# Expert stage: the weighted sum of value rows shared by TensorE and VectorE, four slots in turn

## The chip, the cores and the metric

The kernel runs on one core of a Trainium2 chip. The metric is the device time of one launch in microseconds. The three timed runs before the change took 6592.56, 6595.84 and 6596.48 us; the median is 6595.84 us.

## The reference

A two-layer backbone over 512 latent and 256 context tokens of width 1024. Layer 0 mixes tokens by a bidirectional RWKV-7 scan, layer 1 by chunked gated linear attention; each is followed by PEER, an expert retrieval, and only PEER is touched:

```
q = (xb @ wq).reshape(128, 8, 2, 128)                    # 8 heads, two half queries
s = einsum("thpc,hpnc->thpn", q, sub_keys)               # 128 keys for each half
sv, si = top_k(s, 16); top_s, top_pos = top_k(all 16 x 16 sums of the two halves, 16)
gate = softmax(top_s)                                    # 8 x 16 = 128 experts for each token
ue = take(u, idx); ve = take(v, idx)                     # rows of 1024 fp32 out of 16384
act = gelu(einsum("thkd,td->thk", ue, xb))
out = einsum("thk,thkd->td", gate * act, ve)
```

For every token 128 experts are drawn, each a row of u and a row of v. Layer 0 does this for 768 tokens, layer 1 for 512. All data is fp32.

## The kernel before

PEER is the function `peer`, called once a layer. It goes through tiles of 128 tokens (one token per partition), six in layer 0 and four in layer 1. A tile has 128 slots, slot j being the j-th chosen expert of every token. The tables u and v lie side by side in memory, so one gather of GpSimd (L2086) brings for one slot 128 rows of 8 KB, 1 MB, into one of the RING = 10 ring buffers; its first 1024 columns are the u row, its last 1024 the v row.

On VectorE (`vector_step`), step j does the dot product of slot j (L2307: multiply by h, sum over 1024 columns, into `dots[:, j]`), then two operations of the selection for the tile that follows (`select_vector`, from step FIRST_SIDE = 18 on, 173 in all), and then, for slot o = j - LAG with LAG = 6, the weighted sum L2321: acc = acc + w[o] * v row. Every fourth slot the weights of four slots are made first (L2318, gelu times gate). ScalarE (`scalar_step`) does the gelu of four dots at a time (L2167) and moves the selection's products out of PSUM (L2145, L2150). TensorE does nothing in this stage but the selection's queries (L2122, 16 groups of 8 matmuls a tile) and key scores (L2127), and does them at a tile's start as its partners allow. SyncE loads x, hT and h and stores the tile.

Each engine runs its program in order. GpSimd's `pool_step` issues gather j when the sum of slot j - 10 has been counted in `summed`, which frees that ring buffer, and issues the first ten gathers of the next tile in the same way at a tile's end, as soon as the first quarter of its experts is chosen. VectorE waits at dot j for `gathered[j % 10]`. At the end of a tile VectorE multiplies acc by the output gate (L2327), adds x (L2330), clears acc (L2333), normalises the next tile's gates and starts on its dots. The last tile of each layer has no tile behind it and runs without a selection. Of ten tiles, eight select.

Of the kernel before, what the change touches and what calls it, by code (L numbers as in the profile page):

```python
# [1997 lines left out]
def peer(nc, t, k, layer, mod, h_tok, h_feat, xs, tiles, wq, keys, iota):  # L1998
# [10 lines left out]
    LAG = 6  # L2009
    FIRST_SIDE = 18  # L2010
# [4 lines left out]
    with ExitStack() as held:  # L2015
# [39 lines left out]
        with stage(nc, "ix_ready", "ga_ready", "h_in", "x_in", "ag_in", "dotted", "bent", "weighed", "summed", "finished", "stored",  # L2055
                   "hT_in", "q_mm", "q_moved", "s_mm", "s_moved", "topped", "did", "expd", "selected", "chose", "passed"
                   ) as (block, ix_ready, ga_ready, h_in, x_in, ag_in, dotted, bent, weighed, summed, finished, stored,
# [36 lines left out]

            def pool_step(pool, i, n, m, n_seg):

                pool.wait_ge(ix_ready, n + 1)
                for j in range(RING, SLOTS):
                    pool.wait_ge(summed, n * (SLOTS + 1) + j - RING + 2)
                    pass_waits(pool, passed)  # L2100
                    gather(pool, j, ix)
                if m is not None:
                    pool.wait_ge(selected, m * BLOCKS + 1)
                    for j in sorted(range(RING), key=lambda j: (j - SLOTS) % RING):
                        pool.wait_ge(summed, n * (SLOTS + 1) + SLOTS - RING + (j - SLOTS) % RING + 2)
# [8 lines left out]
            def select_tensor(pe, m):  # L2114
                pe.wait_ge(hT_in, m * 16 + 16)
                if not first(m):
                    pe.wait_ge(q_moved, m * BLOCKS)
                    pe.wait_ge(s_moved, m * BLOCKS)
                for b in range(BLOCKS):
                    for g in range(QB * b, QB * b + QB):  # L2120
                        for c in range(KD):
                            last = pe.matmul(pq[:, g, :], wq[:, c, g * P:(g + 1) * P], hT[:, c, :],  # L2122
                                             start=(c == 0), stop=(c == KD - 1))
                    last.then_inc(q_mm, 1)
                    pe.wait_ge(q_moved, m * BLOCKS + b + 1)
                    for g in range(QB * b, QB * b + QB):
                        last = pe.matmul(pc[:, g, :], qT[b % 2][:, g % QB, :], keys[:, g, :], start=True, stop=True)  # L2127
                    last.then_inc(s_mm, 1)

            def tensor_step(pe, i, n, m, n_seg):  # L2130
                if m is not None:
                    select_tensor(pe, m)
# [4 lines left out]


            def select_scalar(sc, m):
                for b in range(BLOCKS):  # L2140
# [4 lines left out]
                    sc.activation(qT[b % 2][:, :, :], pq[:, gs, :], ACT.Copy).then_inc(q_moved, 1)  # L2145
# [16 lines left out]
            def scalar_step(sc, i, n, m, n_seg):  # L2162
                side = iter(()) if m is None else select_scalar(sc, m)
                for g in range(SLOTS // GROUP):
# [3 lines left out]
                    if g % 5 == 3 and g < 20:  # L2168
                        next(side, None)
# [268 lines left out]
```

## Time and profile before

| | |
|---|---|
| median of three runs | 6595.84 us |
| the profiled execution | 6593.84 us |
| its span | 6592.0 us |
| VectorE busy | 4779.5 us, 73% |
| TensorE busy | 2361.9 us, 36% |
| GpSimd busy | 1569.1 us, 24% |
| ScalarE busy | 699.0 us, 11% |
| gathers (queue q0) | 1342.26 MB, 54.9% of 16 engines' span |

The span runs from the first to the last instruction; the profiled execution's own time is 1.8 us longer. Busy time is that of an engine's own instructions; "idle before" in a group is the time that the engine stood still ahead of them, with the instruction that ended it. The stage in question covers slices 11 to 25 and 31 to 40 of the forty. A stretch of the table of stretches gives busy time and count of each engine, the granted clock of TensorE as a share of full speed, the share of the DMA engines that were busy, and what they moved in GB/s.

### The profile page before, as it was taken

How to read it: one execution, taken by the hardware profiler on the slowest of the kernel's cores; microseconds unless marked ns; L12 is line 12 of the kernel's file. 1: busy time of each engine (PE TensorE's matmuls, PEld its weight loads, DVE VectorE, ACT ScalarE, POOL GpSimd, SP SyncE). 2: the span in 40 equal slices, each digit the busy share in tenths (PEclk: the TensorE clock that was granted, in tenths of full speed). 3: DMA queues.
4: the chain of work that ended last, by engine and by line, in shares of the span. 5: the costliest groups of instructions: out<-in, count | busy, mean ns of one | idle time of the engine just before them, and what ended most of it. 6: DMA issues, size and time to landing. Idle time of an engine off the chain costs nothing. (4 is left out here: it accounts for less than half of the span.)

```text
span 6592.0 us, 78520 instructions
## 1 busy us (share of the span) xinstructions
PE 2361.9 (36%) x27728; PEld 1722.2 (26%) x27728; DVE 4779.5 (73%) x8587; ACT 699.0 (11%) x1519; POOL 1569.1 (24%) x1404
## 2 busy tenths in 40 slices
PE   9698888876510110201001000488463102010000
PEld 1245887874310110201001000246233102010000
DVE  0325555544499899998989999662327989989988
ACT  0103333320100000000000000114110000000000
POOL 0000000000023334333333344000002333333443
PEclk9799999998755555655555555688686556555555
DMA  7434222248579999999999999523735999999998
GB/s 310 144 109 141 66 75 75 61 108 249 195 282 337 357 334 353 347 339 357 335 352 343 348 383 387 179 71 122 281 140 222 335 359 337 338 354 336 362 382 327
DMA packets 551924, 1735.52 MB, mean 263 GB/s; under 512 B 70722, under 2 KB 338418, under 8 KB 382068
## 3 DMA queue, kind: packets, MB, share of 16 engines
q0 software_dynamic: 184320, 1342.26, 54.9%
q1 hardware_dynamic: 311412, 345.23, 15.7%
q10 hardware_dynamic: 55808, 43.10, 2.0%
q8 instruction: 218, 3.57, 0.2%
q14 instruction: 166, 1.36, 0.1%
HBM read 1607.63 MB, written 122.88 MB: 263 GB/s over the span
## 5 line engine op out<-in xcount | busy, mean ns | idle before, releaser
L2086 POOL DMA_INDIRECT pe_ring<-in_experts,pe_ix x1180 | 1404.6, 1190 | 2324.4 <-DVE pe_acc L2321 2290.3
L2307 DVE CUSTOM_DVE_ANT_0 pe_junk<-pe_ring,pe_h 128x1024 f32<-128x1024 f32 x1280 | 1563.9, 1222 | 170.2 <-DMA pe_ring<-in_experts,pe_ix 141.8
L2321 DVE SCALAR_TENSOR_TENSOR pe_acc<-pe_ring,pe_w,pe_acc 128x1024 f32<-128x1024 f32 x1280 | 1637.4, 1279 | 36.4 <-DVE pe_w L2318 0.9
L2122 PE MATMUL pe_pq<-pe_hT,pe_wq 128*128 128x128 f32 x2560 | 341.8, 302 | 1192.2 <-DMA pe_hT<-scratch_h_feat 1192.2
L2122 PEld LDWEIGHTS pe_pq<-pe_hT,pe_wq 128*128 128x128 f32 x2560 | 340.0, 219 | 1194.9 <-issue 1156.2
L2127 PE MATMUL pe_pc<-pe_keys,pe_qT 128*128 128x128 f32 x320 | 75.7, 410 | 1406.6 <-ACT pe_qT L2145 1406.6
L2167 ACT ACTIVATE pe_ge<-pe_dots 128x4 f32<-128x4 f32 x320 | 65.7, 205 | 3630.9 <-DVE pe_dots L2307 3630.9
L2127 PEld LDWEIGHTS pe_pc<-pe_keys,pe_qT 128*128 128x128 f32 x320 | 64.7, 300 | 1414.2 <-ACT pe_qT L2145 1414.2
L2086 POOL DMA_INDIRECT pe_ring<-in_experts,pe_chosen x100 | 109.1, 1091 | 1316.9 <-DVE pe_chosen L2266 1243.3
L898 POOL COPY rk_value<-rk_raw 128x256 f32<-128x256 f32 x24 | 9.6, 400 | 1042.2 <-POOLq L62 601.8
L635 PE MATMUL pj_ps<-pj_w,pj_xm 128*128 128x512 f32 x512 | 219.9, 592 | 0.0
L400 PE MATMUL norm_mix1ps<-ident,norm_mix1h 128*128 128x128 f32 x48 | 11.8, 427 | 554.1 <-DVE norm_mix1h L386 554.1
L935 DVE TENSOR_TENSOR rk_run<-rk_run,rk_ps 128x256 f32<-128x256 f32 x240 | 101.0, 421 | 115.8 <-PE rk_ps L1051 114.7
L259 PE MATMUL mod_ps<-ada_w,cond_act 128*2 128x512 f32 x384 | 166.7, 597 | 16.1 <-DMA ada_b<-in_ada_b 16.1
L1037 PE MATMUL rk_ps<-rk_power 64*64 64x64 f32 x3072 | 171.9, 218 | 0.0
L400 PEld LDWEIGHTS norm_mix1ps<-ident,norm_mix1h 128*128 128x128 f32 x48 | 9.4, 223 | 556.3 <-DVE norm_mix1h L386 541.2
L1051 PE MATMUL rk_ps<-rk_run,rk_power 64*64 64x64 f32 x3840 | 149.1, 218 | 3.6
L973 ACT ACTIVATE rk_power<-rk_ps 128x512 f32<-128x512 f32 (+1 forms) x240 | 133.1, 555 | 141.8 <-PE rk_ps L1041 120.5
L1037 PEld LDWEIGHTS rk_ps<-rk_power 64*64 64x64 f32 x3072 | 141.6, 135 | 0.0
L1041 PE MATMUL rk_ps<-rk_power 64*64 64x64 f32 x2304 | 141.6, 218 | 0.0
L1051 PEld LDWEIGHTS rk_ps<-rk_run,rk_power 64*64 64x64 f32 x3840 | 130.6, 135 | 6.2 <-issue 6.2
L267 DVE TENSOR_TENSOR mod_o<-mod_ps,ada_b 2x512 f32<-2x512 f32 x24 | 16.3, 677 | 159.9 <-PE mod_ps L259 159.9
(301 smaller groups left out, 5184.1 us busy)
## 6 DMA issues: line engine op xcount, KB each, us to landing
ada_w<-in_ada_w SPq DMA_DIRECT2D x24, 2048.0 KB
rk_raw<-scratch_parts SPq DMA_DIRECT2D x48, 512.0 KB, 4.8
scratch_parts<-pj_o SPq DMA_DIRECT2D x42, 512.0 KB, 3.7
pe_ring<-in_experts,pe_ix POOLq DMA_INDIRECT x1180, 6.3
pe_wq<-in_peer_wq SPq DMA_DIRECT2D x16, 1024.0 KB, 13.5
scratch_mb<-rk_mbo SPq DMA_DIRECT2D x48, 256.0 KB, 2.8
scratch_kv<-gh_kvo SPq DMA_DIRECT2D x12, 1024.0 KB, 5.5
rs_map<-scratch_mb SPq DMA_DIRECT2D x22, 512.0 KB, 9.2
```

The source lines that it names most:

```text
L259: last = pe.matmul(ps[i][:, :], act[:, c, :], w[i][:, c, :], start=(c == 0), stop=(c == KD - 1))
L635: last = pe.matmul(ps[n % OB][:, cols], x[:, c, i * P:(i + 1) * P], full_w[m % 2][:, c, cols], start=(c == 0), stop=(c == KD - 1))
L935: dve.tensor_tensor(run[:, us, :], run[:, us, :], by_unit(RUN[g], C), ALU.add).then_inc(run_added, 1)
L973: sc.activation(powers[(j + 1) % 2][:, 4 * g:4 * g + 4, 0:w // C, :].rearrange("p u a n -> p u (a n)"), by_unit(POWER[g], w), ACT.Copy).th ...
L1037: last = pe.matmul(POWER[g][rows, o:o + C], turned_power[rows, :], powers[j % 2][rows, u, 0, :], start=True, stop=True)
L1041: last = pe.matmul(POWER[g][rows, o + C:o + 2 * C], powers[j % 2][rows, u, 0, :], turned_power[rows, :], start=True, stop=True)
L1051: last = pe.matmul(by_unit(RUN[g], C)[rows, u % 4, :], powers[j % 2][rows, u, 0, :], run[rows, u, :], start=True, stop=True)
L2086: pool.indirect_dma_start(ring[j % RING][:, :], None, table, bass.IndirectOffsetOnAxis(ap=index[:, j:j + 1], axis=0)).then_inc(gathered[j ...
L2122: last = pe.matmul(pq[:, g, :], wq[:, c, g * P:(g + 1) * P], hT[:, c, :], start=(c == 0), stop=(c == KD - 1))
L2127: last = pe.matmul(pc[:, g, :], qT[b % 2][:, g % QB, :], keys[:, g, :], start=True, stop=True)
L2307: dve.tensor_tensor_reduce(junk[:, :], ring[j % RING][:, 0:D], h[:, :], 1.0, 0.0, ALU.mult, ALU.add, dots[:, j:j + 1]).then_inc(dotted, 1)
L2321: dve.scalar_tensor_tensor(acc[:, :], ring[o % RING][:, D:2 * D], w[:, o:o + 1], acc[:, :], ALU.mult, ALU.add).then_inc(summed, 1)
```

## The change

The 128 slots are dealt out in groups of four: slots 0 to 3, 8 to 11 and so on to TensorE (`on_pe`), 4 to 7, 12 to 15 and so on to VectorE (`on_dve`). For a slot of its half, ScalarE writes a 128x128 diagonal matrix with the slot's weights (the identity scaled by w per partition), one of DIAGS = 8 buffers; TensorE multiplies it with the v row in two halves of 512 columns and accumulates over the tile's 64 slots in two PSUM banks (`sums`). At the tile's end VectorE adds the two halves to acc. The weights w are now made by ScalarE, one slot at a time. TensorE's queries and key scores are placed between its slots (after slots 2, 22, 42, 62 and 8, 28, 48, 68), with two PSUM banks each in place of whole tensors, and ScalarE takes its steps of them one by one. A ring buffer is freed by TensorE's `summed` or by VectorE's `added`, by the slot's half. LAG goes from 6 to 8, FIRST_SIDE from 18 to 24. RING stays 10.

```diff
@@ -2006,8 +2006,14 @@
 
     n = f"pe{layer}_"
     GROUP = 4
-    LAG = 6
-    FIRST_SIDE = 18
+    FIRST_SIDE = 24
+    DIAGS = 8
+    LAG = 8
+    on_pe = [o for o in range(SLOTS) if o // GROUP % 2 == 0]
+    on_dve = [o for o in range(SLOTS) if o // GROUP % 2 == 1]
+    N_PE, N_DVE = len(on_pe), len(on_dve)
+    QUERY_AT, SCORE_AT = (2, 22, 42, 62), (8, 28, 48, 68)
+    ident = k["ident"]
     BLOCKS, HB = 4, PH // 4
     QB = 2 * HB
     gathered = k["gathered"]
...
+        spread_w = [sb(f"spread{r}", [P, P]) for r in range(DIAGS)]
+        pq = [held.enter_context(nc.psum_tensor(n + f"pq{b}", [P, QB, P], F32)) for b in range(2)]
+        pc = [held.enter_context(nc.psum_tensor(n + f"pc{b}", [P, QB, NK], F32)) for b in range(2)]
+        sums = [held.enter_context(nc.psum_tensor(n + f"sum{b}", [P, 512], F32)) for b in range(2)]
...
+            def wait_free(pool, n, o):
+                if o in on_pe:
+                    pool.wait_ge(summed, n * N_PE + on_pe.index(o) + 1)
+                else:
+                    pool.wait_ge(added, n * (N_DVE + 1) + on_dve.index(o) + 2)
...
                 pool.wait_ge(ix_ready, n + 1)
                 for j in range(RING, SLOTS):
-                    pool.wait_ge(summed, n * (SLOTS + 1) + j - RING + 2)
+                    wait_free(pool, n, j - RING)
                     pass_waits(pool, passed)
                     gather(pool, j, ix)
                 if m is not None:
...
+            def queries(pe, m, b):
+                if b == 0:
+                    pe.wait_ge(hT_in, m * 16 + 16)
+                if b >= 2 or not first(m):
+                    pe.wait_ge(q_moved, m * BLOCKS + b - 1)
+                for g in range(QB):
+                    for c in range(KD):
+                        last = pe.matmul(pq[b % 2][:, g, :], wq[:, c, (QB * b + g) * P:(QB * b + g + 1) * P], hT[:, c, :],
+                                         start=(c == 0), stop=(c == KD - 1))
+                last.then_inc(q_mm, 1)
+
...
             def tensor_step(pe, i, n, m, n_seg):
-                if m is not None:
-                    select_tensor(pe, m)
+                for o in range(SLOTS):
+                    if o in on_pe:
+                        at = on_pe.index(o)
+                        pe.wait_ge(spread, n * N_PE + at + 1)
+                        for half in range(2):
+                            last = pe.matmul(sums[half][:, :], spread_w[at % DIAGS][:, :],
+                                             ring[o % RING][:, D + half * 512:D + half * 512 + 512],
+                                             start=(at == 0), stop=(at == N_PE - 1))
+                        last.then_inc(summed, 1)
+                    if m is not None and o in QUERY_AT:
+                        queries(pe, m, QUERY_AT.index(o))
+                    if m is not None and o in SCORE_AT:
+                        key_scores(pe, m, SCORE_AT.index(o))
...
+                sc.wait_ge(ga_ready, n + 1)
                 for g in range(SLOTS // GROUP):
                     cols = slice(g * GROUP, (g + 1) * GROUP)
                     sc.wait_ge(dotted, n * SLOTS + (g + 1) * GROUP)
                     sc.activation(ge[:, cols], dots[:, cols], ACT.Gelu).then_inc(bent, 1)
-                    if g % 5 == 3 and g < 20:
-                        next(side, None)
+                    sc.wait_ge(bent, n * (SLOTS // GROUP) + g + 1)
+                    for o in range(g * GROUP, (g + 1) * GROUP):
+                        sc.activation(w[:, o:o + 1], ga[:, o:o + 1], ACT.Copy, scale=ge[:, o:o + 1]).then_inc(weighed, 1)
+                    sc.wait_ge(weighed, n * SLOTS + (g + 1) * GROUP)
+                    for o in range(g * GROUP, (g + 1) * GROUP):
+                        if o in on_dve:
+                            continue
+                        at = on_pe.index(o)
+                        if at >= DIAGS:
+                            sc.wait_ge(summed, n * N_PE + at - DIAGS + 1)
+                        sc.activation(spread_w[at % DIAGS][:, :], ident[:, :], ACT.Copy, scale=w[:, o:o + 1]).then_inc(spread, 1)
+                    if g % 5 in (1, 3) and g < 20:
                         next(side, None)
...
                     o = j - LAG
-                    if o >= 0:
-                        if o % GROUP == 0:
-                            cols = slice(o, o + GROUP)
-                            g = o // GROUP + 1
-                            dve.wait_ge(bent, n * (SLOTS // GROUP) + g)
-                            dve.tensor_tensor(w[:, cols], ge[:, cols], ga[:, cols], ALU.mult).then_inc(weighed, 1)
-                            dve.wait_ge(weighed, n * (SLOTS // GROUP) + g)
-                        dve.wait_ge(summed, n * (SLOTS + 1) + o + 1)
+                    if o in on_dve:
+                        at = on_dve.index(o)
+                        dve.wait_ge(weighed, n * SLOTS + o + 1)
+                        dve.wait_ge(added, n * (N_DVE + 1) + at + 1)
                         dve.scalar_tensor_tensor(acc[:, :], ring[o % RING][:, D:2 * D], w[:, o:o + 1], acc[:, :],
-                                                 ALU.mult, ALU.add).then_inc(summed, 1)
+                                                 ALU.mult, ALU.add).then_inc(added, 1)
                 for _ in side:
                     pass
-                dve.wait_ge(summed, (n + 1) * (SLOTS + 1))
                 dve.wait_ge(ag_in, 16 * (n_seg + 1))
+                dve.wait_ge(summed, (n + 1) * N_PE)
+                dve.wait_ge(added, (n + 1) * (N_DVE + 1))
+                for half in range(2):
+                    cols = slice(half * 512, half * 512 + 512)
+                    dve.tensor_tensor(acc[:, cols], sums[half][:, :], acc[:, cols], ALU.add).then_inc(finished, 1)
+                dve.wait_ge(finished, n * 4 + 2)
                 dve.tensor_tensor(acc[:, :], acc[:, :], ag[:, :], ALU.mult).then_inc(finished, 1)
-                dve.wait_ge(finished, n * 2 + 1)
+                dve.wait_ge(finished, n * 4 + 3)
                 dve.wait_ge(x_in, n * 16 + 16)
                 dve.tensor_tensor(x[:, :], x[:, :], acc[:, :], ALU.add).then_inc(finished, 1)
                 if m is not None:
-                    dve.wait_ge(finished, n * 2 + 2)
-                    dve.memset(acc[:, :], 0.0).then_inc(summed, 1)
+                    dve.wait_ge(finished, n * 4 + 4)
+                    dve.memset(acc[:, :], 0.0).then_inc(added, 1)
                     normalise(dve, m)
```

`key_scores` holds the old key-score matmuls of one block, waits for q_moved of its block and, from block 2 on or in later tiles, for s_moved of two blocks before; `tensor_first` calls queries and key_scores for the four blocks. SyncE's wait for `finished` counts 4 in place of 2 a tile.

## Rows read from the trace of the kernel before

**Rows 1.** The page: busy time by engine, and DMA in 40 slices.

```profile
PE 2361.9 (36%) x27728; PEld 1722.2 (26%) x27728; DVE 4779.5 (73%) x8587; ACT 699.0 (11%) x1519; POOL 1569.1 (24%) x1404
...
DMA  7434222248579999999999999523735999999998
```

**Rows 2.** Table of stretches: selecting tile, two last tiles, sum of six selecting.

```profile
2240.00:2625.00 385.00, 43.35 (x288) 42.33 (x288) 363.81 (x673) 14.01 (x43) 149.95 (x126) 0.55 0.94 342
...
3812.00:4157.00 345.00, 0.00 (x0) 0.00 (x0) 314.58 (x420) 6.57 (x32) 149.56 (x118) 0.50 0.94 374
6212.00:6566.00 354.00, 0.00 (x0) 0.00 (x0) 314.73 (x417) 6.57 (x32) 150.82 (x118) 0.50 0.94 365
...
sum 2311.00, PE 245.01 PEld 239.00 DVE 2189.74 ACT 84.28 POOL 886.35; mean PE 40.83 PEld 39.83 DVE 364.96 ACT 14.05 POOL 147.72
```

**Rows 3.** Waits: a selecting tile (2240 to 2625), a last tile (3812 to 4157).

```profile
POOL pe_ring L2086 <- DVE pe_acc L2321: 239.5, 118, 20.4
...
DVE pe_junk L2307 <- DMA pe_ring<-in_experts,pe_ix: 21.5, 27, 1.9
```

**Rows 4.** Line 2307 within the selecting tile 2240 to 2625.

```profile
L2307 DVE CUSTOM_DVE_ANT_0 pe_junk<-pe_ring,pe_h x128: 1217/1220/1277, 2240.2 to 2615.6; 128x1024 f32<-128x1024 f32 x128
...
  DMA pe_ring<-in_experts,pe_ix: 11.7, 14
```

**Rows 5.** Timeline: start us, us, engine line op, out<-in; [idle before <-releaser].

```profile
1853.92 0.16 DVE L2318 TENSOR_TENSOR pe_w<-pe_ge,pe_ga 128x4 f32<-128x4 f32 x1
1854.22 1.28 DVE L2321 SCALAR_TENSOR_TENSOR pe_acc<-pe_ring,pe_w,pe_acc 128x1024 f32<-128x1024 f32 x1
1855.42 1.22 DVE L2307 CUSTOM_DVE_ANT_0 pe_junk<-pe_ring,pe_h 128x1024 f32<-128x1024 f32 x1
1856.32 1.13 POOL L2086 DMA_INDIRECT pe_ring<-in_experts,pe_ix  x1 [49.70 <-DVE pe_acc L2321]
...
1856.56 1.28 DVE L2321 SCALAR_TENSOR_TENSOR pe_acc<-pe_ring,pe_w,pe_acc 128x1024 f32<-128x1024 f32 x1
...
1857.76 1.22 DVE L2307 CUSTOM_DVE_ANT_0 pe_junk<-pe_ring,pe_h 128x1024 f32<-128x1024 f32 x1
```

**Rows 6.** DMA view of 2745:2800, 1792:1826, 4100:4146 (median us to landing); line 2086's landings.

```profile
pe_ring<-in_experts,pe_ix POOLq DMA_INDIRECT x19, 5.7
...
pe_ring<-in_experts,pe_chosen POOLq DMA_INDIRECT x10, 12.7
...
DMA packets 2584, 18.78 MB, mean 408 GB/s; under 512 B 292, under 2 KB 292, under 8 KB 292
...
DMA to landing us min/median/max: 5.4/6.6/20.0
```

**Rows 7.** The page's groups: xcount | busy us, mean ns of one | idle before.

```profile
L2086 POOL DMA_INDIRECT pe_ring<-in_experts,pe_ix x1180 | 1404.6, 1190 | 2324.4 <-DVE pe_acc L2321 2290.3
...
L2167 ACT ACTIVATE pe_ge<-pe_dots 128x4 f32<-128x4 f32 x320 | 65.7, 205 | 3630.9 <-DVE pe_dots L2307 3630.9
...
L267 DVE TENSOR_TENSOR mod_o<-mod_ps,ada_b 2x512 f32<-2x512 f32 x24 | 16.3, 677 | 159.9 <-PE mod_ps L259 159.9
```

**Rows 8.** TensorE groups by shape, and a burst of queries in the timeline.

```profile
L635 PE MATMUL pj_ps<-pj_w,pj_xm 128*128 128x512 f32 x512 | 219.9, 592 | 0.0
...
L1680 PE MATMUL gh_ps<-gh_la,masks 128*128 128x512 f32 x24 | 17.0, 849 | 4.1 <-ACT gh_de L1723 4.1
...
2003.65 8.51 PE L2122 MATMUL pe_pq<-pe_hT,pe_wq 128*128 128x128 f32 x64
```

**Rows 9.** ScalarE groups by shape: a 128x128 activation.

```profile
L2155 ACT ACTIVATE pe_prob<-pe_prob 128x128 f32<-128x128 f32 x10 | 3.1, 309 | 75.1 <-DVE pe_prob L2271 75.1
```

**Rows 10.** Timeline: the turn from one tile to the next.

```profile
2624.83 1.28 DVE L2321 SCALAR_TENSOR_TENSOR pe_acc<-pe_ring,pe_w,pe_acc 128x1024 f32<-128x1024 f32 x1
2626.15 1.22 DVE L2327 TENSOR_TENSOR pe_acc<-pe_acc,pe_ag 128x1024 f32<-128x1024 f32 x1
...
2631.30 1.23 DVE L2307 CUSTOM_DVE_ANT_0 pe_junk<-pe_ring,pe_h 128x1024 f32<-128x1024 f32 x1 [0.34 <-DVE pe_ga L2295]
```

More of the change, by code:

```diff
@@ L2053, in all_tiles @@
             step(eng, hi - 1, hi - 1 - lo, None, n_seg)
-        with stage(nc, "ix_ready", "ga_ready", "h_in", "x_in", "ag_in", "dotted", "bent", "weighed", "summed", "finished", "stored",
+        with stage(nc, "ix_ready", "ga_ready", "h_in", "x_in", "ag_in", "dotted", "bent", "weighed", "spread", "summed", "added", "finished", "stored",
                    "hT_in", "q_mm", "q_moved", "s_mm", "s_moved", "topped", "did", "expd", "selected", "chose", "passed"
-                   ) as (block, ix_ready, ga_ready, h_in, x_in, ag_in, dotted, bent, weighed, summed, finished, stored,
+                   ) as (block, ix_ready, ga_ready, h_in, x_in, ag_in, dotted, bent, weighed, spread, summed, added, finished, stored,
                          hT_in, q_mm, q_moved, s_mm, s_moved, topped, dve_did, expd, selected, chose, passed):
@@ L2104, in pool_step @@
                     for j in sorted(range(RING), key=lambda j: (j - SLOTS) % RING):
-                        pool.wait_ge(summed, n * (SLOTS + 1) + SLOTS - RING + (j - SLOTS) % RING + 2)
+                        wait_free(pool, n, SLOTS - RING + (j - SLOTS) % RING)
                         pass_waits(pool, passed)
@@ L2111, in _ @@
                 all_tiles(pool, gather_first, pool_step)
[L2114 to L2118, printed above, removed]
-                for b in range(BLOCKS):
[L2120 to L2128, printed above, removed]
@@ new lines, in key_scores, with tensor_first @@
+            def key_scores(pe, m, b):
+                pe.wait_ge(q_moved, m * BLOCKS + b + 1)
+                if b >= 2 or not first(m):
+                    pe.wait_ge(s_moved, m * BLOCKS + b - 1)
+                for g in range(QB):
+                    last = pe.matmul(pc[b % 2][:, g, :], qT[b % 2][:, g, :], keys[:, QB * b + g, :], start=True, stop=True)
+                last.then_inc(s_mm, 1)
+            def tensor_first(pe):
+                for b in range(BLOCKS):
+                    queries(pe, 0, b)
+                    key_scores(pe, 0, b)
@@ L2144, in select_scalar @@
                         sc.wait_ge(s_mm, m * BLOCKS + b - 1)
-                    sc.activation(qT[b % 2][:, :, :], pq[:, gs, :], ACT.Copy).then_inc(q_moved, 1)
+                    sc.activation(qT[b % 2][:, :, :], pq[b % 2][:, :, :], ACT.Copy).then_inc(q_moved, 1)
                     yield
@@ L2331, in vector_step @@
                 if m is not None:
[L2332 to L2333 removed]
+                    dve.wait_ge(finished, n * 4 + 4)
+                    dve.memset(acc[:, :], 0.0).then_inc(added, 1)
                     normalise(dve, m)
```

10 lines of the change are left out of this document (3 added, 7 removed).

## Prediction

> **What bounds the kernel now.** The page's busy line and DMA line come first [rows 1]: VectorE is busy 73% of the span, and through the two expert stages (slices 14 to 24 and 32 to 40) the DMA engines stand at 9 tenths. Both look full, so the stretches have to be told apart. The table of stretches [rows 2] cuts out single tiles of 128 tokens, from the first dot product to the end of the last weighted sum. A tile that also selects the experts of the next tile takes 385 us (2311 us for six of them, and the one shown), DMA moving 342 GB/s; the last tile of each layer selects nothing and takes 345 and 354 us, at 374 and 365 GB/s. The waits [rows 3] separate the two: in the selecting tile VectorE waits 11.7 us for gathers [rows 4], so its own work is the bound; in the last tiles it waits 21.5 us and the gathers are close behind. GpSimd waits 239.5 us of a tile for VectorE's L2321: a gather leaves only when the weighted sum has freed its ring buffer. That last wait costs nothing today, and it is what the change touches.
>
> One step of VectorE without selection is a dot product and a weighted sum, 1857.76 - 1855.42 = 2.34 us [rows 5]. 128 dots span 375.4 us [rows 4]; take off the 11.7 us of waiting, six steps of 1.22 us without a sum [rows 4], 121 of 2.34 us and 30 weight products of 0.3 us (1854.22 - 1853.92): 64.3 us are left for 87 steps (173 selection operations, two to a step), c = 0.75 us a step.
>
> The time that a buffer takes to come round: the sum that starts at 1854.22 ends when VectorE moves on at 1855.42, GpSimd issues at 1856.32, 0.9 us later [rows 5]. From issue to landing a gather takes 5.7 us (median) where few are under way, 5.4 at the least, 12.7 in a burst of ten [rows 6]. So 0.9 + 5.7 = 6.6 us, and I take 6.7 for VectorE's own wake. Today gather j+10 leaves after sum j, that is after dot j+6, and dot j+10 is three steps away: 3 x 2.34 = 7.0 us, just enough.
>
> **The change, part by part.**
> *Work taken off VectorE.* 64 of 128 sums go (64 x 1.20 = 77 us a tile) and 32 weight products (5 us). If VectorE stayed the bound, this would be the gain.
>
> *LAG 6 to 8.* The ring still has 10 buffers. Sum j now follows dot j+8, so gather j+10 leaves with one step of VectorE (dot j+9) left before dot j+10 wants it. One step is 3.1 us, the way round 6.7. GpSimd issues in order, so this holds for the half of the buffers that VectorE frees, and TensorE's half waits behind them. With slots counted modulo 8 (0 to 3 TensorE, 4 to 7 VectorE), gathers 14 to 17 leave one by one after sums 4 to 7 (steps 12 to 15), and 18 to 21, long free, follow 17 in a burst (1.2 us each on GpSimd [rows 7], under DMA's pace). In the burst DMA's pace counts: 1.05 MB at 408 GB/s is 2.57 us in a dense stretch [rows 6], at a whole last tile's 374 GB/s 2.8 us; I take 2.6 and keep 2.8 for the range. A period of 8 slots, with S = 2.34 + c, by two chains:
> - sum 4 done, step 13 (S), wait 6.7 to dot 15, S, wait 6.7 to dot 17, three more landings (7.8) to dot 20, S to the next sum 4: 28.2 + 3c.
> - sum 4 done, wait 6.7 to dot 14, S, wait 6.7 to dot 16, four landings (10.4) to dot 20, S: 28.5 + 2c.
> The longer decides: 28.5 us without selection, 30.45 with. Today's periods are 8 x 3.09 = 24.7 and 8 x 2.7 = 21.6 us. The 77 us of saved sums become waiting.
>
> One rule speaks for less. The row says 5.7 us from issue to landing. The Trainium skill (DMA: Bandwidth & Descriptors, Anatomy of one DMA) gives about 2.0 us plus bytes over 436 GB/s, an estimate of 4.4 us here. By it the sum below would come out some 380 us lower. The median of 19 gathers in this trace, and the minimum of 1280, stand above it, so I keep 5.7.
>
> *Start of a tile.* The ring is refilled late: gathers 8 and 9 of the next tile leave after steps 126 and 127, buffers 0 to 7 behind them, 2.6 us apart, so that buffer 3 lands 17.0 us after step 127. VectorE gets there after four sums (5.2), 1.35 us of additions, the turn of 2631.30 - 2626.15 = 5.2 us [rows 10] and three dots (3.8), 15.5 us: dot 3 waits 1.5 us. Then the first sums are TensorE's. A 128x512 fp32 matmul is two records of 0.43 us at the upper clock level, and the nearest row below it has 0.71 a record [rows 8]; a slot is two matmuls, so 1.7 to 3.4 us, and I take 3.4, since GpSimd stays idle between. ScalarE comes before it: gelu 0.2, four weights at 0.2, a spread at 0.31 [rows 7, 9], 1.5 us to the first matmul. Slots 0, 1, 2 are summed at 11.4, 14.8 and 18.2 us. Then 64 records of queries, 8.5 us [rows 8], stand ahead of slot 3: 30 us, gather 13 at 31, dot 13 at 36.5 us. Without queries, 28.5.
>
> *The rest of the tile.* From dot 13 to dot 125 are 14 periods. Selection covers steps 24 to 110, 10.9 of them: 10.9 x 30.45 + 3.1 x 28.5 = 420.3 us; 14 x 28.5 = 399 without. From dot 125: S (2.34), 6.7, dot and sum 127 (2.34), four sums left at 1.3: 16.6 us. So a selecting tile is 36.5 + 420.3 + 16.6 = 473.4 us against 385, a last tile 28.5 + 399 + 16.6 = 444.1 against 349.5 on average.
>
> *The end.* Two additions out of PSUM, 128x512, at 0.68 us by the nearest row, 2x512 [rows 9]: 1.35 us a tile on VectorE between L2321 and L2327 [rows 10]; at most 1.22 us each, the time of L2327. They wait for TensorE's last slots 120 to 123, whose dots lie four steps back: nothing.
>
> *Hidden or nothing.* ScalarE gets 4 weights (0.8 us) a group and 4 spreads (1.2) every other group: 2.3 us in 15, while VectorE waits for gathers; its weights are wanted four dots later. Where ScalarE itself waits for q_mm at g = 1, it holds up the spreads of slots 8 to 11 by some 10 us, which are wanted 15 us later. TensorE's turn is 4 x 3.4 = 13.6 us of 28; queries after slot 42 put slot 43 near 25 us after its dot, when its gather is due at 24.5, and if the queries run at the lower level that period is 3 us longer (8 times: 27 us, range). Halving PSUM for pq and pc adds waits for q_moved that ScalarE has long met. SP's loads and its store keep their places, the counts alone differ. VectorE's wait for weighed stands before sums only. If VectorE's cover, its own waiting, went away, c would count in all 8 steps.
>
> **Sum.** 8 selecting tiles: 8 x (88.4 + 1.35) = 718. 2 last tiles: 2 x (94.6 + 1.35) = 192. Together 910 us on the profiled execution's 6593.8 (span 6592.0, 1.8 us around it; the median of the three runs is 2 us above it): 7504, and as median 7505.
>
> **The rivals.**
> - *The relief shows.* If a gather came round within one step of VectorE, DMA would set the pace everywhere: 8 tiles fall from 385 to the last tiles' 350, 10 x 1.35 come on top, 6594 - 280 + 14 = 6328 us. For it: the DMA line is full, and VectorE is the bound of 8 tiles in 10. Against it: it needs a way round under 3.1 us, and no gather of 1280 landed in less than 5.4. It would also be right if I misread which sum a gather waits for.
> - *Shorter way round.* In the stretch of the 5.7 us, one gather is still under way when the next is issued. If half of its 2.6 us stands in the 5.7, a lone gather takes 4.4, and the two waits of a period shrink by 1.3 each: 14 x 2.6 + 1.3 = 37.7 us a tile, 377 in all, 7128 us. Against it: the minimum of 5.4. The page of the Trainium skill named above gives the same 4.4.
> - *TensorE sets the release.* Four slots take 13.6 us of a period of 28.5, so from 7 us a slot (a matmul of 3.5 us, against the 0.86 to 1.7 of the rows) TensorE would be the bound itself. Short of that, the queries behind slots 2 and 42 can do it: at the lower level all through they are 17 us, and if each of the two blocks then puts off a period by 10 us, 8 x 2 x 10 = 160 us come on top, 7665 us. For it: ScalarE and GpSimd wait for TensorE in order. Against it: most of a period's landings are queued by then.
>
> **How the numbers follow.** Forecast 0.80, with its own range 7350 to 7690: 140 periods at 1 us either way (landings 2.5 to 2.8 apart, wake, c), 8 us of each start if TensorE's clock is up. The relief 0.10, the shorter way 0.06, TensorE 0.04. The predicted time is the forecast's, 7505. The range goes from 7220, part of the way to the shorter round, to 7700. A measurement here tells 0.2% (13 us) from no change: faster 0.10, same 0.01, slower 0.89.
>
> **What would show it.** In the changed profile: GB/s near 290 in the expert stages where it was 342; VectorE's wait for gathers at L2307 over 100 us a tile in place of 11.7, always before dots 6, 7, 0 and 1 modulo 8; POOL issues as four single ones 3 to 7 us apart and four close together; issue to landing still 5.5 to 5.8 for the single ones; the dots of a selecting tile 466 us long (375 today). Wrong if the waits are spread evenly, if VectorE waits for TensorE's sums, or if a tile takes 350 us.

## The result and the profile after

The changed kernel takes 7662.45 us (median of 4 runs, 7653.56 to 7678.43) against 6595.26 us of the kernel before (4 runs): ratio 1.162, 95% interval 1.160 to 1.164. The forecast was 7505 us, in a range of 7220 to 7700. The profiled execution of the changed kernel has a span of 7676.6 us, 1084.6 more than before; 910 were worked out.

The page of the changed kernel: span, busy time, DMA in 40 slices, and three groups (xcount | busy us, mean ns | idle before, what ended it):

```profile
span 7676.6 us, 85250 instructions
...
PE 3763.9 (49%) x30288; PEld 2260.9 (29%) x30288; DVE 4035.3 (53%) x7647; ACT 1173.6 (15%) x3439; POOL 1425.3 (19%) x1404
...
DMA  6443222555777777676777777335357777777776
...
L2158 PE MATMUL pe_sum<-pe_ring,pe_spread 128*128 128x512 f32 x2560 | 1486.3, 743 | 3195.3 <-ACT pe_spread L2211 3195.3
L2350 DVE CUSTOM_DVE_ANT_0 pe_junk<-pe_ring,pe_h 128x1024 f32<-128x1024 f32 x1280 | 1567.5, 1225 | 2033.7 <-DMA pe_ring<-in_experts,pe_ix 1954.2
L2094 POOL DMA_INDIRECT pe_ring<-in_experts,pe_ix x1180 | 1266.7, 1074 | 3541.8 <-DVE pe_acc L2360 2915.3
```

VectorE had 73% and has 53%, and DMA stands at 6 to 7 tenths in the stage where it stood at 9 [rows 1]. No engine is full any more, and the kernel is slower: a first sign of a wait that goes in a circle. VectorE's idle time ahead of L2350 (the old L2307) is 2033.7 us, nearly all ended by the landing of a gather. The gathers (L2094, the old L2086) in their turn wait 2915.3 us for VectorE's L2360 (the old L2321) [rows 7]. TensorE's idle time (L2158) was ended by ScalarE's spreads. GpSimd waits for TensorE's L2158 too, but for 293.1 us in all, a tenth of what it waits for VectorE.

The table of stretches for a selecting tile and for a last tile, here each cut from its first dot to its last (columns: stretch, busy time and count of PE, PEld, DVE, ACT, POOL, granted clock, DMA share, GB/s), and line 2350 in that selecting tile:

```profile
3353.00:3830.00 477.00, 179.84 (x544) 93.08 (x544) 282.17 (x571) 58.78 (x228) 127.58 (x118) 0.68 0.71 272
4344.00:4798.00 454.00, 149.74 (x256) 60.96 (x256) 227.40 (x314) 54.58 (x220) 139.01 (x119) 0.65 0.75 289
```

```profile
L2350 DVE CUSTOM_DVE_ANT_0 pe_junk<-pe_ring,pe_h x128: 1214/1225/1241, 3353.3 to 3830.3; 128x1024 f32<-128x1024 f32 x128
...
  DMA pe_ring<-in_experts,pe_ix: 185.4, 91
  DMA pe_ring<-in_experts,pe_chosen: 5.7, 4
```

The 128 dots of this selecting tile span 477 us (375.4 before, 466 forecast), those of the last tile 454; DMA moves 272 and 289 GB/s in place of 342 and 374 [rows 2], and VectorE waits 191.1 us for gathers where it waited 11.7 [rows 4].

The circle itself, in the timeline (start us, us, engine, line, operation; in brackets the idle time before and its releaser). L2350 are dots 109 to 112, L2360 the sums of slots 100 to 103, L2094 gathers 110 to 115:

```profile
3261.86 1.28 DVE L2360 SCALAR_TENSOR_TENSOR pe_acc<-pe_ring,pe_w,pe_acc 128x1024 f32<-128x1024 f32 x1
...
3263.05 1.22 DVE L2350 CUSTOM_DVE_ANT_0 pe_junk<-pe_ring,pe_h 128x1024 f32<-128x1024 f32 x1
...
3263.94 1.14 POOL L2094 DMA_INDIRECT pe_ring<-in_experts,pe_ix  x1 [12.24 <-DVE pe_acc L2360]
...
3264.51 1.28 DVE L2360 SCALAR_TENSOR_TENSOR pe_acc<-pe_ring,pe_w,pe_acc 128x1024 f32<-128x1024 f32 x1
...
3266.60 0.94 POOL L2094 DMA_INDIRECT pe_ring<-in_experts,pe_ix  x1 [1.53 <-DVE pe_acc L2360]
...
3270.22 1.22 DVE L2350 CUSTOM_DVE_ANT_0 pe_junk<-pe_ring,pe_h 128x1024 f32<-128x1024 f32 x1 [4.43 <-DMA pe_ring<-in_experts,pe_ix]
...
3271.58 1.28 DVE L2360 SCALAR_TENSOR_TENSOR pe_acc<-pe_ring,pe_w,pe_acc 128x1024 f32<-128x1024 f32 x1
3273.66 0.94 POOL L2094 DMA_INDIRECT pe_ring<-in_experts,pe_ix  x1 [6.12 <-DVE pe_acc L2360]
3274.15 1.22 DVE L2350 CUSTOM_DVE_ANT_0 pe_junk<-pe_ring,pe_h 128x1024 f32<-128x1024 f32 x1 [1.29 <-DMA pe_ring<-in_experts,pe_ix]
...
3275.30 1.28 DVE L2360 SCALAR_TENSOR_TENSOR pe_acc<-pe_ring,pe_w,pe_acc 128x1024 f32<-128x1024 f32 x1
...
3277.40 0.94 POOL L2094 DMA_INDIRECT pe_ring<-in_experts,pe_ix  x1 [2.80 <-DVE pe_acc L2360]
3278.64 0.94 POOL L2094 DMA_INDIRECT pe_ring<-in_experts,pe_ix  x1 [0.30 <-issue]
3279.45 1.22 DVE L2350 CUSTOM_DVE_ANT_0 pe_junk<-pe_ring,pe_h 128x1024 f32<-128x1024 f32 x1 [2.86 <-DMA pe_ring<-in_experts,pe_ix]
3279.89 1.59 POOL L2094 DMA_INDIRECT pe_ring<-in_experts,pe_ix  x1 [0.31 <-issue]
```

The sum at 3261.86 frees a buffer, GpSimd issues at 3263.94, 0.9 us after VectorE has moved on, and the dot that needs this gather starts at 3270.22, after 4.43 us of standing still. Only one dot lay in between, the one at 3263.05. The sum behind it at 3271.58 releases the issue at 3273.66, whose dot starts at 3279.45, and so on. When the last of VectorE's four sums is done, the gathers into the buffers that TensorE freed long ago go out in a burst (3278.64, 3279.89, and two more). Over all gathers of this trace with a slot number of 22 and more, issue to landing is 5.61 to 5.80 us (median) for slots 6, 7, 0 and 1 modulo 8, and landing to dot 0.15 us.

### The profile page after: what moved, and what is told of

It reads as the page before. It is cut to its first block and busy times, and to the rows that moved or that the text cites. A ratio compares the mean times of both kernels' runs of the same rounds, so it can differ in the third digit from the quotient of the medians.

```text
span 7676.6 us, 85250 instructions
## 1 busy us (share of the span) xinstructions
PE 3763.9 (49%) x30288; PEld 2260.9 (29%) x30288; DVE 4035.3 (53%) x7647; ACT 1173.6 (15%) x3439; POOL 1425.3 (19%) x1404
## 5 line engine op out<-in xcount | busy, mean ns | idle before, releaser
L2158 PE MATMUL pe_sum<-pe_ring,pe_spread 128*128 128x512 f32 x2560 | 1486.3, 743 | 3195.3 <-ACT pe_spread L2211 3195.3
L2350 DVE CUSTOM_DVE_ANT_0 pe_junk<-pe_ring,pe_h 128x1024 f32<-128x1024 f32 x1280 | 1567.5, 1225 | 2033.7 <-DMA pe_ring<-in_experts,pe_ix 1954.2
L2094 POOL DMA_INDIRECT pe_ring<-in_experts,pe_ix x1180 | 1266.7, 1074 | 3541.8 <-DVE pe_acc L2360 2915.3
L2158 PEld LDWEIGHTS pe_sum<-pe_ring,pe_spread 128*128 128x128 f32 x2560 | 599.5, 243 | 4031.7 <-ACT pe_spread L2211 3306.1
L2360 DVE SCALAR_TENSOR_TENSOR pe_acc<-pe_ring,pe_w,pe_acc 128x1024 f32<-128x1024 f32 x640 | 816.3, 1275 | 2.4
L2094 POOL DMA_INDIRECT pe_ring<-in_experts,pe_chosen x100 | 103.2, 1032 | 1328.5 <-DVE pe_chosen L2309 1239.6
L2135 PE MATMUL pe_pq<-pe_hT,pe_wq 128*128 128x128 f32 x2560 | 307.6, 283 | 79.5 <-DMA pe_hT<-scratch_h_feat 79.5
L2135 PEld LDWEIGHTS pe_pq<-pe_hT,pe_wq 128*128 128x128 f32 x2560 | 305.5, 200 | 97.7 <-issue 58.4
L2203 ACT ACTIVATE pe_w<-pe_ga,pe_ge 128x1 f32<-128x1 f32 x1280 | 273.1, 284 | 10.8 <-ACT pe_ge L2200 0.4
L635 PE MATMUL pj_ps<-pj_w,pj_xm 128*128 128x512 f32 x512 | 219.9, 592 | 0.0
L2211 ACT ACTIVATE pe_spread<-ident,pe_w 128x128 f32<-128x128 f32 x640 | 205.0, 391 | 14.0
L635 PEld LDWEIGHTS pj_ps<-pj_w,pj_xm 128*128 128x128 f32 x512 | 97.3, 190 | 122.5 <-issue 122.5
## 6 DMA issues: line engine op xcount, KB each, us to landing
pe_wq<-in_peer_wq SPq DMA_DIRECT2D x16, 1024.0 KB, 14.1
```

The costliest lines, as they stand in the source:

```text
L635: last = pe.matmul(ps[n % OB][:, cols], x[:, c, i * P:(i + 1) * P], full_w[m % 2][:, c, cols], start=(c == 0), stop=(c == KD - 1))
L2094: pool.indirect_dma_start(ring[j % RING][:, :], None, table, bass.IndirectOffsetOnAxis(ap=index[:, j:j + 1], axis=0)).then_inc(gathered[j ...
L2135: last = pe.matmul(pq[b % 2][:, g, :], wq[:, c, (QB * b + g) * P:(QB * b + g + 1) * P], hT[:, c, :], start=(c == 0), stop=(c == KD - 1))
L2158: last = pe.matmul(sums[half][:, :], spread_w[at % DIAGS][:, :], ring[o % RING][:, D + half * 512:D + half * 512 + 512], start=(at == 0), ...
L2203: sc.activation(w[:, o:o + 1], ga[:, o:o + 1], ACT.Copy, scale=ge[:, o:o + 1]).then_inc(weighed, 1)
L2211: sc.activation(spread_w[at % DIAGS][:, :], ident[:, :], ACT.Copy, scale=w[:, o:o + 1]).then_inc(spread, 1)
```

## The experiments

Each has the kernel before beside it on the same chip, and its ratio is to that. From chip to chip the kernel before took 6580 to 6607 us, so the medians of two experiments compare to some 26 us only; where less is at stake, the stretches within the traces decide. Theory A is the prediction's: a buffer's way round (release, issue, landing, 6.6 to 7 us) against the steps of VectorE that are left when it comes free, which is RING - LAG. Rivals: B, TensorE and ScalarE free their half too late; C, TensorE's reads of the ring hold up the landings.

### LAG alone, in the changed kernel

One constant is changed, to 7 as here, and to 6, 5 and 4:

```diff
-    LAG = 8
+    LAG = 7
```

> The changed kernel with LAG = 7. Theory A: two steps of VectorE for a way round of 6.7 us, 6.2 us with selection and 4.7 us without: a small wait stays in each period, periods of about 25 us with selection and 23 without, tiles of 380 and 366 us, 6660 us (6600 to 6760). Rivals B and C: as with LAG = 8 within 100 us, 7550 to 7660 us.

> The changed kernel with LAG = 6 in place of 8, all else as changed. Theory A (the way round of a ring buffer, 6.6 to 7.2 us, against one step of VectorE): a gather for VectorE's half now leaves three steps ahead of its dot, the wait goes and DMA sets the pace, tiles of 340 to 355 us, 6270 to 6360 us in all. Rival B (TensorE and ScalarE free their half of the buffers too late): LAG does not touch them, 7450 to 7660 us. Rival C (TensorE reading the ring and DMA writing it hold each other up): the landings stay slow, above 6900 us.

> The changed kernel with LAG = 5. A buffer of VectorE's half comes free 5 slots ahead of its next dot. Theory A: way round 7 us against four steps of 1.3 to 3.1 us; DMA's pace of 2.49 us a landing, as with LAG = 4, with a small wait left where the four steps hold no sums: between 6152 us (LAG 4) and 6451 us (LAG 6), nearer to the first, 6160 to 6250 us.

> The changed kernel with LAG = 4. Theory A: from LAG 6 on DMA sets the pace, so nothing more is won, 6220 to 6340 us, within 1% of LAG = 6; a sum now comes right after the dots of its group, and if ScalarE's gelu and weights (four of 0.28 us) were in the way, VectorE would wait up to 1.5 us for them in each group of its half, 16 x 1.5 x 10 = 240 us, hidden where it waits for DMA. Rival B: no change against LAG = 8.

| LAG | us, median | ratio to before, interval | dots of a selecting tile, us |
|---|---|---|---|
| 8 | 7662.45 | 1.162 (1.160 to 1.164) | 477 |
| 7 | 6876.38 | 1.045 (1.043 to 1.047) | 399 |
| 6 | 6450.57 | 0.980 (0.978 to 0.982) | 356 |
| 5 | 6182.5 | 0.940 (0.938 to 0.941) | 330 |
| 4 | 6151.98 | 0.936 (0.934 to 0.938) | 325 |

The tile is the fourth of layer 0 in each, from dot 0 to dot 127; in the kernel before it took 375. One constant, which touches neither TensorE's nor ScalarE's work, takes 1510 us away, and with LAG 6, as in the kernel before, nothing of the loss is left; so B and C fall as its causes. The sizes were off for theory A too: LAG 7 came out 116 us above the top of its range, LAG 6 90 us above, LAG 4 68 us below; LAG 5 lies inside. At LAG 7 a period of 8 slots took 25.9 us with selection and 24.7 without, where 25 and 23 were expected. The expectations had DMA's pace reached from LAG 6 on, with tiles of 340 us and more, 2.7 us a landing. It is 2.49 us, and at LAG 6 it is not reached: VectorE waits 769.6 us in all for gathers there, against 476.0 at LAG 4. What LAG 4 looks like, by its group of line 2350, the stretch of its second tile, and the DMA view of 30 us in the third (2730 to 2760):

```profile
L2350 DVE CUSTOM_DVE_ANT_0 pe_junk<-pe_ring,pe_h 128x1024 f32<-128x1024 f32 x1280 | 1563.8, 1222 | 533.1 <-DMA pe_ring<-in_experts,pe_ix 476.0
...
2191.00:2520.00 329.00, 178.41 (x544) 92.26 (x544) 281.39 (x574) 60.64 (x234) 148.59 (x124) 0.75 0.97 396
...
DMA packets 1734, 12.62 MB, mean 421 GB/s; under 512 B 194, under 2 KB 194, under 8 KB 194
...
pe_ring<-in_experts,pe_ix POOLq DMA_INDIRECT x12, 10.4
```

DMA is busy 97% of the tile at 396 GB/s, and in the 30 us it moves 421, which is 1.05 MB in 2.49 us. Issue to landing is 10.4 us there, because each gather queues behind three or four others: a long way round that costs nothing, since enough of them are under way. VectorE still waits 476 us in all. That is mostly DMA's own pace: over all gathers the median distance from landing to landing is 2.49 us.

### LAG alone, in the kernel before

The same constant is set to 8 as here, and to 4:

```diff
-    LAG = 6
+    LAG = 8
```

> The kernel before with LAG = 8 in place of 6 (FIRST_SIDE stays 18), no sharing between engines. Theory A: every gather leaves one step ahead of its dot; two slots take one way round and one step, 6.7 + 3.1 = 9.8 us with selection, 9.0 without, so tiles of 595 and 560 us and 8740 us in all (8500 to 8950). Rivals B and C, which lay the loss on TensorE's part: 6600 to 6700 us.

> The kernel before with LAG = 4 in place of 6 and nothing shared. Theory A: gathers leave two steps earlier, which VectorE, the bound of eight tiles, cannot use: the 11.7 us of waits in a selecting tile go at most, and the last tiles come near the pace of DMA, 6480 to 6560 us. If the 430 us that the changed kernel with LAG = 4 won over the kernel before came from LAG alone, this would show 6150 to 6200 us; if they take both, LAG and sharing, 6480 or more.

With LAG 8: 8766.11 us (8759.05 to 8797.53), ratio 1.335 (1.331 to 1.338), against 8740 worked out. No work is shared with TensorE here, and the loss is twice that of the change. Its timeline shows the circle without a burst, each buffer one step ahead:

```profile
2703.64 1.27 DVE L2321 SCALAR_TENSOR_TENSOR pe_acc<-pe_ring,pe_w,pe_acc 128x1024 f32<-128x1024 f32 x1
...
2705.71 0.94 POOL L2086 DMA_INDIRECT pe_ring<-in_experts,pe_ix  x1 [1.99 <-DVE pe_acc L2321]
...
2708.30 1.23 DVE L2307 CUSTOM_DVE_ANT_0 pe_junk<-pe_ring,pe_h 128x1024 f32<-128x1024 f32 x1 [3.40 <-DMA pe_ring<-in_experts,pe_ix]
...
2710.14 1.28 DVE L2321 SCALAR_TENSOR_TENSOR pe_acc<-pe_ring,pe_w,pe_acc 128x1024 f32<-128x1024 f32 x1
2711.34 1.22 DVE L2307 CUSTOM_DVE_ANT_0 pe_junk<-pe_ring,pe_h 128x1024 f32<-128x1024 f32 x1
2712.23 1.14 POOL L2086 DMA_INDIRECT pe_ring<-in_experts,pe_ix  x1 [5.58 <-DVE pe_acc L2321]
...
2713.69 1.27 DVE L2321 SCALAR_TENSOR_TENSOR pe_acc<-pe_ring,pe_w,pe_acc 128x1024 f32<-128x1024 f32 x1
2715.77 0.94 POOL L2086 DMA_INDIRECT pe_ring<-in_experts,pe_ix  x1 [2.40 <-DVE pe_acc L2321]
2718.32 1.23 DVE L2307 CUSTOM_DVE_ANT_0 pe_junk<-pe_ring,pe_h 128x1024 f32<-128x1024 f32 x1 [3.35 <-DMA pe_ring<-in_experts,pe_ix]
```

From dot 2708.30 to dot 2718.32 are two slots, 10.0 us (9.8 expected): the sum that begins at 2710.14 leads to the issue at 2712.23, and that gather's dot starts at 2718.32, 8.2 us after the sum began. So the changed kernel's TensorE half does not make the harm. By the two timelines it softens it: its buffers come free early, and their gathers go out in bursts.

With LAG 4: 6426.94 us (6423.56 to 6429.66), ratio 0.973 (0.971 to 0.974), 53 us below the expected range. A stretch of 370 us, from 11 us behind the first dot of the second tile to 6 us into the third, and the page's group of line 2307:

```profile
2240.00:2610.00 370.00, 42.77 (x288) 41.74 (x288) 361.72 (x675) 14.01 (x43) 149.81 (x127) 0.56 0.96 360
...
L2307 DVE CUSTOM_DVE_ANT_0 pe_junk<-pe_ring,pe_h 128x1024 f32<-128x1024 f32 x1280 | 1562.4, 1221 | 22.9 <-DMA pe_ring<-in_experts,pe_chosen 6.2
```

VectorE's idle time before its dots is down to 22.9 us in the whole kernel (the page of the kernel before has 170.2 for this group), and it is busy 361.7 of 370 us: in a selecting tile VectorE is now the pure bound. In the last tiles the dots 13 to 125 take 278.8 us, 2.49 a slot, where the kernel before took 300 and 309. The last tiles of the kernel before were therefore not at DMA's pace, as the prediction had read them, but held by the ring, with 7.0 us of steps against a way round of 6.7. And 2.49 us is the pace at LAG 4 in both kernels, with TensorE reading the ring and without: its reads do not hold up the landings.

LAG 4 alone wins 2.7%, LAG 4 with sharing 6.4%. Sharing is worth 3.7 points once the ring is fed.

### RING in place of LAG

To make room for an eleventh buffer, two of the diagonal matrices go and the dot product's discarded output moves to PSUM:

```diff
-RING = 10
+RING = 11
...
-    DIAGS = 8
+    DIAGS = 6
...
-        h, x, ag, acc, junk = (sb(b, [P, D]) for b in ("h", "x", "ag", "acc", "junk"))
+        h, x, ag, acc = (sb(b, [P, D]) for b in ("h", "x", "ag", "acc"))
+        junk = held.enter_context(nc.psum_tensor(n + "junk", [P, D], F32))
```

> The changed kernel (LAG 8) with RING = 11 in place of 10; to make room, DIAGS is 6 and the dot product's discarded output goes to the two free PSUM banks. Theory A: what counts is RING - LAG, the buffers that are ahead of the dot when one comes free; 3 here as in LAG = 7 with 10 buffers, so 6876 us as measured there (6790 to 6950). If instead LAG itself (the age of a sum) costs the time, or TensorE and ScalarE do (fewer DIAGS would then hurt too), it stays near 7660 us.

6830.68 us (6820.74 to 6848.97), ratio 1.034 (1.031 to 1.036). One buffer more does what one step of LAG less did (6876.38 us, 1.045): dots 13 to 125 of a selecting tile take 358 to 365 us in both, 434 in the changed kernel. What RING 11 has over LAG 7 lies for the most part at the tiles' starts, which are 48 us shorter in all ten together; there an eleventh buffer is filled ahead. It is the difference of the two that counts, and not the age of a sum.

### TensorE's work halved

TensorE leaves out the second half of its sums, except for the tile's first slot:

```diff
-                        for half in range(2):
+                        for half in range(1 if at else 2):
...
-                                             start=(at == 0), stop=(at == N_PE - 1))
+                                             start=(at == 0), stop=(half == 1 or at == N_PE - 1))
```

> The changed kernel (LAG 8) in which TensorE multiplies only the first 512 columns of its slots (the second half for the tile's first slot alone), so that half of its sums is left out. Theory A: TensorE's turn is covered by the way round of VectorE's buffers, so the periods stay at 31 and 29.5 us and only the start of a tile gets shorter by 3 to 5 us: 7600 to 7660 us. Rival B: TensorE sets the release, its time falls by half, 4 slots x 1.5 us a period and more than 500 us in all: below 7200 us.

7656.99 us (7653.35 to 7681.17), ratio 1.159 (1.157 to 1.162), the changed kernel's time within its runs, although TensorE is busy 524 us less (3239.6 for 3763.9). Dots 13 to 125 of a selecting tile take 431 to 435 us, as in the changed kernel (432 to 436), and the way to dot 13 is 2.6 us shorter on average. Behind dot 13 TensorE's part is covered in full, and rival B is out in its general form.

### The queries one slot later

```diff
-    QUERY_AT, SCORE_AT = (2, 22, 42, 62), (8, 28, 48, 68)
+    QUERY_AT, SCORE_AT = (3, 22, 43, 62), (8, 28, 48, 68)
```

> The changed kernel (LAG 8) with the queries of blocks 0 and 2 after slots 3 and 43 in place of 2 and 42. By the step on the start of a tile, slot 3 no longer stands behind the queries and their wait for hT, gather 13 leaves 10 to 25 us earlier, and dot 13 of a selecting tile comes at 26 to 30 us in place of 31 to 46 (37.9 on average): 60 to 100 us less, 7560 to 7600 us. If the start is bound by the late refill of the ring, no change (7640 to 7680 us).

7601.33 us (7597.35 to 7611.56), ratio 1.151 (1.149 to 1.153): 61 us less than the changed kernel by the medians, 1 us above the expected range. Dot 13 of the selecting tiles comes at 25.6 to 33.5 us, on average 27.6, in place of 30.9 to 46.4, on average 37.9; 8 x 10.3 = 82 us, and the two profiled executions are 81 us apart. This is the one place where TensorE's order did set a release, as the prediction's step on the start had it. Behind slot 42 it did not: from dot 37 to dot 61 the selecting tiles take 93.5 us on average in the changed kernel and 93.1 us here.

### The best of them together

> The changed kernel with LAG = 4 and the queries of blocks 0 and 2 after slots 3 and 43. The start of a tile is by now at DMA's pace in all tiles but the third (dot 13 at 30 us, 44 us in the third): only that one's start shortens, 6130 to 6155 us; if the late queries push slots 8 to 11, a few us worse.

> LAG = 4, the queries after slots 3 and 43, and RING = 11 (DIAGS 6, the dot product's discarded output in PSUM). Theory A: with LAG = 4 DMA already lands a gather each 2.49 us, so an eleventh buffer can only start a tile one gather earlier: 6110 to 6150 us. If the gaps that are left are DMA running dry now and then, up to 5 us a tile more, 6080 us.

LAG 4 with the queries after slots 3 and 43: 6089.3 us (6083.48 to 6091.12), ratio 0.925 (0.924 to 0.927). It is 41 us under the expected range, which had seen the gain in the third tile alone. There the start is 15 us shorter, as expected, but dots 13 to 125 give 13 us back. The gain lies in the other selecting tiles, where it was not foreseen: dots 0 to 13 take 26 us in place of 30, and dots 45 to 61 of the second tile 38.9 in place of 43.1. Those are the dots behind slot 43, whose sum no longer stands behind a block of queries; that this is the cause was not tried by itself. With RING 11 on top: 6063.86 us (6061.39 to 6070.62), ratio 0.922 (0.921 to 0.923), 7.8% under the kernel before; expected were 6110 to 6150, or 6080 if DMA still ran dry now and then, and the result lies nearer to the latter. Of its 329 to 338 us from tile to tile 319 are 128 landings at 2.49 us, so little is left for VectorE or TensorE to win here.

## Why the prediction was right, and where its sum was short

*What bounds the kernel.* The reading of the selecting tiles held (VectorE: with a fed ring and half of its sums gone, the fourth tile's dots take 325 us for 375, and with a fed ring alone 361.7 of 370 us are VectorE's work). The reading of the last tiles as close to DMA's pace was wrong: they were at the ring's limit, as LAG 4 in the kernel before showed with 2.49 us a slot. The 408 GB/s row of [rows 6] stood nearer to the truth than the tile's 374.

*The mechanism.* The way round was forecast at 6.7 us against one step; the traces give 0.9 + 5.6 to 5.8 + 0.15. For slots 7 modulo 8 the mean from issue to landing is 6.1 us and in the last tiles 6.8; there two gathers 2.4 us apart are under way together, closer than DMA's 2.49, which is a likely cause and was not tried by itself. LAG 8 in the kernel before (8766 against 8740 us) and RING 11 confirm it from two sides. Of the signs given for it, two were off: in the selecting tile DMA moves 272 GB/s and not near 290, and VectorE waits before 95 dots of the tile and not only before the 64 of slots 6, 7, 0 and 1 modulo 8 (the dot at 3254.53 of a slot 2 stood still for 1.58 us), since within a burst DMA's pace, 2.5 us, is slower than a step without a sum.

*The terms of the sum*, from dot to dot of the trace:

| term, us | worked out | measured |
|---|---|---|
| start to dot 13, selecting tile | 36.5 | 37.9 (30.9 to 46.4) |
| start to dot 13, last tile | 28.5 | 31.5 |
| dots 13 to 125, selecting tile | 420.3 | 433.6 |
| dots 13 to 125, last tile | 399 | 417.1 |
| dot 125 to dot 127 | 9.0 | 10.1 |
| from dot 127 to the next tile's dot 0 | 14.1 | 13.9 to 14.3 in three tiles, 19.4 to 19.9 in five |

The five longer turns were some 6 us longer than the others before, too (21 to 22 us for 15 to 16). The short term is the period: 31.0 us on average in a selecting tile for 30.0 (420.3 / 14), and 29.8 in a last tile for 28.5. That gives 8 x 13.3 + 2 x 18.1 = 143 us; the starts give 17, the step to dot 127 gives 11, together 171, and 910 + 171 = 1081 of the 1084.6.

The mis-sized terms lie on the first of the prediction's two chains. The traces show that it decides in both kinds of tile; the prediction let the second decide without selection. In a last tile its two ways round, to dots 15 and 17, took 7.6 and 7.1 us for 6.7 each, and the three landings from dot 17 to dot 20 took 8.0 for 7.8; with 0.15 in the steps that makes 29.8 us for the chain's 28.2. In a selecting tile the ways took 7.0 each, the landings 8.3 and the three steps 3.0 each for 3.1, 31.2 us for 30.45. Of the three landings only the last two come at DMA's pace, 2.5 us apart; dot 18 follows dot 17 after 2.9 us in a last tile and 3.2 in a selecting one. The ways round of the second chain, to dots 14 and 16, held: 6.8 each.

*The start.* The right place, but with another shape than forecast. The start of the second tile, in the timeline (SPq is SyncE's DMA queue):

```profile
2346.35 0.56 SPq L2080 DMA_DIRECT2D pe_hT<-scratch_h_feat  x1
...
2351.52 8.44 PE L2158 MATMUL pe_sum<-pe_ring,pe_spread 128*128 128x512 f32 x12 [29.70 <-ACT pe_spread L2211]
...
2360.77 0.94 POOL L2094 DMA_INDIRECT pe_ring<-in_experts,pe_ix  x1 [0.58 <-issue]
...
2368.98 10.13 PE L2135 MATMUL pe_pq<-pe_hT,pe_wq 128*128 128x128 f32 x64 [9.02 <-DMA pe_hT<-scratch_h_feat]
...
2378.94 1.88 PE L2158 MATMUL pe_sum<-pe_ring,pe_spread 128*128 128x512 f32 x4
...
2381.63 0.94 POOL L2094 DMA_INDIRECT pe_ring<-in_experts,pe_ix  x1 [19.93 <-PE pe_sum L2158]
```

The three slots ahead of the queries take 8.44 us, 2.8 a slot, for 3.4 taken. Then TensorE waits 9.02 us for hT, which is issued at 2346.35 and lands 22.5 us later, behind the ring's refill; the 64 records of queries take 10.1 us, and only then comes slot 3, and GpSimd, which had issued last at 2360.77, goes on at 2381.63. The wait for hT was not in the working. It runs from 1.4 us (in the fourth tile) to 10.5 (in the third), so the single tiles spread over 15 us. That the mean came out near the forecast, 37.9 for 36.5, is in part luck: the slots were cheaper than taken, the queries dearer (10.1 us for 8.5), and the wait was left out. In the kernel before, the same load landed in 9 us (median) and no ring buffer waited for it; the change put slot 3's release behind it.

*The end of a tile*, here of the second (L2369 are the two additions out of PSUM, L2371 the old L2327):

```profile
2829.30 1.26 DVE L2350 CUSTOM_DVE_ANT_0 pe_junk<-pe_ring,pe_h 128x1024 f32<-128x1024 f32 x1 [0.80 <-DMA pe_ring<-in_experts,pe_ix]
...
2830.50 6.55 DVE L2360 SCALAR_TENSOR_TENSOR pe_acc<-pe_ring,pe_w,pe_acc 128x1024 f32<-128x1024 f32 x5
2837.09 1.29 DVE L2369 TENSOR_TENSOR pe_acc<-pe_sum,pe_acc 128x512 f32<-128x512 f32 x2
2838.41 1.22 DVE L2371 TENSOR_TENSOR pe_acc<-pe_acc,pe_ag 128x1024 f32<-128x1024 f32 x1
...
2843.56 1.22 DVE L2350 CUSTOM_DVE_ANT_0 pe_junk<-pe_ring,pe_h 128x1024 f32<-128x1024 f32 x1 [0.34 <-DVE pe_ga L2338]
```

The two additions take 1.29 us in all, 1.35 were taken from a row of 2x512 (it stands in [rows 7]). From dot 127 at 2829.30 to the next dot 0 at 2843.56 are 14.3 us, as worked out with [rows 10].

*What was hidden.* ScalarE's group costs what was taken. A weight is 284 ns long and a spread 391 ns, but in a row they overlap: four weights took 0.85 us and four spreads 1.28 (at 3258.53 and 3259.49), and by the page they come to 273.1 and 205.0 us in all, 0.21 and 0.32 us each for the 0.2 and 0.31 taken. All of it is covered: VectorE stands still ahead of its sums for 2.4 us in the whole kernel at LAG 8, for 9.1 us at LAG 4, and for 21.5 us at LAG 4 with the later queries.

*The rivals.* The relief that was forecast away does exist, and on the other side of LAG: 6328 us was worked out for it and 6152 reached with LAG 4. That is more than was worked out, because a gather can land each 2.49 us and not only each 2.7. The shorter way round (4.4 us) is refuted: issued with nothing else under way, behind slot 21, a gather landed after 5.8 us (median of 252 in the changed kernel) and 5.7 (with LAG 8 in the kernel before), no sooner than the 5.7 and 5.4 of those with one other under way; the least of all is 5.1. The Trainium skill (DMA: Bandwidth & Descriptors, Anatomy of one DMA) gives 2.0 us plus bytes over 436 GB/s. Against this trace the variable part, an estimate of 2.4 us, fits the 2.49 from landing to landing; the fixed part is 3.1 here, from issue to landing less 2.5, and the measurement decides.

TensorE as the bound is refuted by the halved multiplication, apart from the start of a tile and the 61 us of the queries. Its price of 7665 us lies next to the measured 7662, nearer than the forecast, but that is chance: it wanted 10 us behind each of the slots 2 and 42, and behind slot 42 nothing was put off. The missing time is spread over all the periods.

## What to carry to other kernels

Before work is taken off an engine, ask what its steps do besides: here they also free ring buffers, and the time to compare is the way round of a buffer (release, issue, landing) with the steps that are left between the release and the next use, RING - LAG of them. A single constant can turn a gain of 6% into a loss of 16%; one that gives the partners "a little more time" costs ring depth, and the cheapest experiment is to sweep it. When a profile shows every engine and DMA with idle time and two waits that end each other, look for the ring between them.

## What the runs showed of the hardware

- A 1 MB gather of 128 rows of 8 KB lands no sooner than 5.1 us after its issue, with at most one other under way after 5.4 to 5.8 (medians), though DMA can deliver one each 2.49 us (421 GB/s). For that pace several have to be under way. In the selecting tiles behind slot 21, an issue found 1.7 others under way on average at LAG 8, 2.5 at LAG 6 and 3.4 at LAG 4, and the landings came 3.9, 2.9 and 2.6 us apart. With LAG 4 the median from issue to landing is 10.5 us.
- In fp32, a record of a 128x512 matmul took 0.43 us at a granted clock of 1.00, the upper level (L635). After 29.7 us without a matmul 12 of them took 8.44 us, 0.70 each, in a stretch of granted clock 0.64. In the group at 3259.95, after 20.7 us without one, weight loads followed each other every 0.86 us at first (granted clock 0.52) and every 0.43 us from 3265.8 on (1.00). Over a whole tile of the changed kernel the granted clock was 0.65 to 0.68.
- A copy by ScalarE with a scale per partition is recorded with 284 ns for 128x1 and 391 ns for 128x128, against 205 ns for a gelu over 128x4 and 309 ns for an exponential over 128x128 in the kernel before. In a row of four such copies one starts every 0.19 us, and every 0.30 us with 128x128, so what they cost the engine is less than what one of them lasts.
